# Score products ahead of value products within a group of the token mixer

### Which function is being tuned?

```
for i in range(S // Q_BLOCK):                 # 16 blocks of 128 queries
    z = q_i @ k[:end].T * scale               # "scores"
    mask = s_idx < t_idx
    log1m = where(mask, log_sigmoid(-z), 0)
    between = cumsum_from_right(log1m) - log1m
    attn = where(mask, exp(log_sigmoid(z) + between), 0)
    out_i = attn @ v[:end]                    # "values"
y = sigmoid(gate_A) * (conv_branch @ w_a) + sigmoid(gate_B) * (out @ w_b)
```

### What does the change do?

In TensorE's program the score products of a group now stand directly behind its turn, ahead of the value products. Nothing is added or taken away, and no other engine's program changes.

```
                         turn(h, t, r)
+                        ha, ta = ahead_of(h, t)
+                        scores(ha, ta, ahead_banks(h, t, r))
                         if t % 2 == 1 and r > 0:
                             values(h, t // 2, r - 1)
                         if t % 2 == 0 and r == 0 and t > 0:
                             values(h, t // 2 - 1, PAIR_GROUPS[t // 2 - 1] - 1)
-                        ha, ta = ahead_of(h, t)
-                        scores(ha, ta, ahead_banks(h, t, r))
                         fill(h, GR_BEFORE[t] + r)
```

### Where does the old version spend its time?

How to read it: one execution, slowest core, us unless ns; L and a number is a source line. 1 busy time by engine, 2 the same in 40 slices (tenths; PEclk the granted TensorE clock), 3 DMA queues, 4 the chain that set the end, 5 groups by cost and what they waited for, 6 DMA issues and landing times. The chain is left out here.

```text
span 2812.9 us, 36342 instructions
## 1 busy us (share of the span) xinstructions
PE 2510.5 (89%) x12521; PEld 2094.3 (74%) x12522; DVE 1479.9 (53%) x1894; ACT 1114.9 (40%) x1814; POOL 825.8 (29%) x707
## 2 busy tenths in 40 slices
PE   5999899999999999999968969983998999999970
PEld 4788678778888888888856758773887888888750
DVE  6122155656566656565632256765446544526636
ACT  2122144545454545454420012112456545536633
POOL 2111022542222223222202235455222222223236
PEclk9999899999999999999989989995999999999985
DMA  7699666776756584746456646423467655736835
GB/s 265 244 317 314 234 212 206 237 219 207 219 174 207 181 242 143 226 145 207 139 188 217 177 147 232 142 98 120 134 188 238 203 146 175 208 89 201 262 75 239
DMA packets 258778, 549.56 MB, mean 195 GB/s; under 512 B 23860, under 2 KB 93608, under 8 KB 258024
## 3 DMA queue, kind: packets, MB, share of 16 engines
q1 hardware_dynamic: 236072, 483.07, 51.9%
q0 software_dynamic: 15248, 46.62, 7.7%
q10 hardware_dynamic: 7344, 18.35, 1.7%
HBM read 394.94 MB, written 153.02 MB: 195 GB/s over the span
## 5 line engine op out<-in xcount | busy, mean ns | idle before, releaser
L92 PE MATMUL mx_acc<-u_u,mx_w_hi 128*128 128x512 f32 x1792 | 571.6, 400 | 1.5 <-DMA mx_w_lo<-halves 1.5
L701 POOL TENSOR_TENSOR mx_wt<-mx_wt,mx_rest 128x127 f32<-128x127 f32 (+15 forms) x128 | 271.3, 2120 | 743.3 <-DVE mx_rest L903 743.3
L92 PEld LDWEIGHTS mx_acc<-u_u,mx_w_hi 128*128 128x128 f32 x1792 | 326.2, 190 | 65.9 <-DMA mx_w_lo<-halves 1.9
L911 DVE TENSOR_TENSOR mx_wt_lo<-mx_p_t,mx_wt_hi 128x512 fp32r<-128x512 f32 (+2 forms) x320 | 192.2, 605 | 326.2 <-ACT mx_wt_hi L866 324.5
L92 PE MATMUL mx_acc<-u_u,mx_w_lo 128*128 128x512 f32 x896 | 353.0, 394 | 0.0
L866 ACT ACTIVATE mx_wt_hi<-mx_p_t 128x512 fp32r<-128x512 f32 (+2 forms) x320 | 170.8, 534 | 406.5 <-PE mx_p_t L753 360.5
L903 DVE TENSOR_TENSOR_SCAN mx_rest<-mx_rest,mx_zero 128x128 f32<-128x128 f32 (+15 forms) x128 | 314.2, 2455 | 8.6 <-ACT mx_wt L848 8.6
L92 PE MATMUL moe_p_gu<-moe_gu_hi,moe_x_hi 128*128 128x512 f32 x656 | 262.3, 400 | 15.1 <-DVE moe_gu_lo L1879 13.0
L92 PE MATMUL moe_p_gu<-moe_gu_hi,moe_x_lo 128*128 128x512 f32 x656 | 258.0, 393 | 0.0
L92 PE MATMUL moe_p_gu<-moe_gu_lo,moe_x_hi 128*128 128x512 f32 x656 | 257.8, 393 | 0.0
L847 ACT ACTIVATE mx_rest<-mx_p_z 128x512 f32<-128x512 f32 (+2 forms) x320 | 171.0, 534 | 100.1 <-PE mx_p_z L740 59.0
(11 more groups left out here) (244 smaller groups left out, 5168.2 us busy)
## 6 DMA issues: line engine op xcount, KB each, us to landing
mx_w_hi<-halves SPq DMA_DIRECT2D x98, 512.0 KB, 3.9
mx_w_lo<-halves SPq DMA_DIRECT2D x98, 512.0 KB, 5.3
keep_stay<-in_w_gate SPq DMA_DIRECT2D x64, 512.0 KB, 4.3
keep_stay<-in_w_up SPq DMA_DIRECT2D x64, 512.0 KB, 5.2
keep_stay<-in_w_down SPq DMA_DIRECT2D x32, 1024.0 KB, 6.8
u_saved<-u_u SPq DMA_DIRECT2D x4, 4096.0 KB, 19.6
mx_w_mod<-in_w_ada SPq DMA_DIRECT2D x64, 256.0 KB, 5.0
gate_t<-mx_g_out SPq DMA_DIRECT2D x64, 256.0 KB, 5.1
```

The source lines that it names most:

```text
L92: mm = pe.matmul(out, a, b, start=first and n == 0, stop=last and n == len(pairs) - 1, skip_group_check=True)
L701: pool.tensor_tensor(wt[:, t % 2, 0:w - 1], wt[:, t % 2, 0:w - 1], rest[:, t % 2, 1:w], ALU.mult).then_inc(m["weights_done"], 1)
L911: dve.tensor_tensor(wt_lo[:, first:first + k - j], p_t[:, n % TR, 0:(k - j) * P].rearrange("p (j t) -> p j t", t=P), f32(wt_hi[:, first:fi ...
```

### How fast was the old version?

| | |
|---|---|
| median of three runs | 2813.47 us |
| the profiled execution's own time | 2814.47 us |
| its span, first to last instruction | 2812.9 us |
| TensorE busy with products, of the span | 2510.5 us (89%) |
| TensorE busy with weight loads | 2094.3 us (74%) |
| VectorE, ScalarE, GpSimd busy | 1479.9, 1114.9, 825.8 us |
| mean granted TensorE clock | 0.949 |
| `mixer`, from its first turn to its last product | 340.9 to 1415 us |

### What was predicted before the run?

TensorE was taken as the bound, in flight 129.70 of 131.60 us a settled head. The terms 7 x 0.80 + 0.5 - 1.3 gave +4.8 us, so a median of 2818.3 us; range 2812.5 to 2824.5 (8 in 10).

### Did it help?

Change in run time: +0.22%.

Over 20 runs of each kernel the median went from 2813.09 to 2818.42 us, +5.3 us. The ratio is 1.0022, with a 95% interval of 1.0016 to 1.0028. The change makes the kernel slower by about 0.2%. The forecast was 2818.3 us.

The account below looks back on a forecast made before the run.

Parts of the forecast that it names:

- Group (2, 0): Scores delay `high` and its ring, so the turn of block 3 comes 0.80 us later in heads 2 to 8: 5.6 us.
- the waits for GpSimd's weights: Sign: TensorE's waits at turns grow from 16.0 to some 21 or 22 us, with about seven more waits.
- Not given back at (5, 0): The 0.88 us wait at the turn of (5, 0) keeps its length; rival that the ring catches up there: 2812.7, chance 0.22 together.
- Group (4, 0): `high` comes 0.52 us later, covered by VectorE's convolution with about 0.2 us left: cost 0; thin-cover rival 4.2 us, chance 0.10.
- The first head: In (2, 0) the value products now stand behind the wait for k: cost 0.5 us, bounds 0.3 and 1.0.
- The forecast of ScalarE's waits for value products: Sign: these waits of `high` grow by 0.80 and 0.52 us, from 46.0 to some 56 us.
- The gain at the value products of (13, 2): Scores in front cover the 0.11 us wait for `low` of (13, 1): gain 1.3 us over eight heads.
- The pace at the boundaries: 127 score-to-value boundaries: taken as 0 within -6 to +12 us; rival at 0.10 us each: 2831, chance 0.08.
- the forecast's own sign of a price at the boundaries: A settled head of another length than 132.3 us without a wait that explains it would show boundaries cost.
- The sum: Whole kernel: 7 x 0.80 + 0.5 - 1.3 = +4.8 us, median 2818.3 us, +0.17%.
- The clock: Rival: TensorE's clock falls behind the new gap in each head, 11 us more if all eight cost it: 2829; chance 0.10.
- The prediction's loss of 1.4 us behind the longest wait: In the second head, seven fill products came 0.2 us late each behind that wait, at granted clock 0.62.

Follow-up runs that it names:

- old order and the own place: Kernel before, old order everywhere, block 2's turned weights kept in places 8 to 10 of the buffer; 0.9991 of the kernel before.
- new order and the own place: Changed kernel with block 2's turned weights kept in places 8 to 10 instead of 0 to 2; 1.0001 of the kernel before.
- the larger dose: Changed kernel with one fill step (0.69 us) of group (2, 0) also ahead of the value products; 1.0038 of the kernel before, 2821.53 us.
- the failed fill: Kernel before with fill steps added in (3, 0), (12, 1), (14, 3), removed in (9, 1), (11, 1), (13, 1); 1.0107 of the kernel before.

### Why was the prediction right, and where it was off?

**Group (2, 0).** Held, in mechanism and size. Forecast: turn of block 3 at 0.87 us behind the fill; measured 0.88. Forecast 16.0 to 21 or 22 us in the waits for GpSimd's weights, seven more of them; measured 21.6 and seven, though the new ones show only 5.1 of the 5.6 us, as their brackets are 0.16 shorter than the gaps. Confirmed from four sides: (2, 0) alone does it, all others alone do not, it goes with the buffer place, and it grows one for one.

**Not given back at (5, 0).** Held: the wait there did not shrink. It is 0.96 instead of 0.88 us in the fifth head, with 0.95 in other heads of the kernel before.

**Group (4, 0).** Held: 0 us within the measurement, with 0.31 us of cover left where about 0.2 was forecast.

**The first head.** Mis-sized in part, and for the rest it can't be read. The turn of block 3 in the first head started 20.66 us after that of block 0 (341.16 to 361.82) instead of 19.61 (340.87 to 360.48). One part of that is in the rows:

```profile
355.42 0.48 PE L739 MATMUL mx_p_z<-mx_k_hi,mx_q 128*128 128x128 f32 x1 [5.64 <-DMA mx_k_lo<-qk_lo]
...
356.12 0.52 PE L774 MATMUL mx_p_o<-mx_wt_hi,mx_v 128*128 128x256 f32 x1
...
356.97 1.16 PE L92 MATMUL mx_acc<-u_u,mx_w_hi 128*128 128x512 f32 x2
```

k came at the same moment as in the earlier trace rows (355.42 beside 355.31), and the value products behind it ran at the low clock: 0.85 us (356.12 to 356.97) where the forecast took "the plain length", 0.50. The fill behind them took 4.85 us (to 361.82) instead of 4.46 (356.02 to 360.48), since TensorE stayed at the low level longer: 0.50 was granted from 355.40 to 361.00, in the kernel before from 355.30 to 359.50. That length is not the order's doing. The kernel with the old order and the own place stood at 0.50 from 356.40 to 361.90 and has 20.70 us from turn to turn; the one with the new order and the own place stood there from 354.40 to 358.30 and has 19.78. Over all runs of this study, the larger dose aside, the old order in (2, 0) gives 19.5 to 20.7 us and the new one 19.5 to 20.8, so one pair of traces does not size this term.

The forecast of ScalarE's waits for value products, 56 us, was too low. They are

```profile
ACT mx_wt_hi L866 <- PE mx_p_o L772: 62.9, 16, 10.0
```

and the longest, 10.0 us, is the first head's `high` (2.52 before), which now waits through the transfer of k with the value products. The forecast had said that the value products come to stand behind that transfer and left `high` out of its figure.

**The gain at the value products of (13, 2).** Held, in mechanism and size, but it does not show in the length of a head. From the first transpose to the first fill product that group took 1.98 us before (988.83 in the earlier trace rows to 990.81) and 1.85 after:

```profile
990.81 0.62 PE L92 MATMUL mx_acc<-u_u,mx_w_hi 128*128 128x512 f32 x2
```

```profile
992.39 0.60 PE L753 MATMUL mx_p_t<-keep_ident,mx_wt 128*128 128x128 f32 x4
...
994.24 0.63 PE L92 MATMUL mx_acc<-u_u,mx_w_hi 128*128 128x512 f32 x2
```

(The first fence is the kernel before, the second the changed one.) It is as much in every head but the second, where the wait fell from 1.4 to 0.9 us as forecast, so the term of 1.3 us is right.

**The pace at the boundaries.** This step failed. It was taken as 0 within -6 to +12 us, on the nearest rows, and is 0.14 to 0.16 us a head, some 1.2 us in all. That is why the head with the new order in all groups but (2, 0) has 131.55 us beside 131.60, and not 0.11 less, and why a settled head of the changed kernel has 132.42 us where 132.3 was forecast: the forecast's own sign of a price at the boundaries, a length without a wait, at a small size.

**The sum.** With the measured terms it is 5.6 for (2, 0), less 1.3 for (13, 2), and 1.2 for the boundaries: +5.5 us without the first head. The stage grew by 5.5 us and the median by 5.3. That these agree so well is partly luck, as is the forecast's +4.8: it left out 1.2 us at the boundaries, and the first two heads vary by more than that between executions. From its turn (1, 0) to that of the second head the first head took 140.51 us in the kernel before, 141.57 and 144.55 in two others with the old order in (2, 0). What is firm is the settled part: heads four to seven are each 0.76 to 0.89 us longer.

**The clock.** The rival did not occur: the settled heads are at 1.00 in the changed kernel, and at 1.00 with gaps of 1.57 us. Behind the wait of 3.40 us in the failed fill the clock was 0.68 for 2.8 us. The Trainium skill ("TensorE: Matmul & The Clock Gate", section "HAM oscillation") says that TensorE is throttled again over such a wait and starts cold behind it; the trace agrees for this one. The prediction held the rule against the seven new gaps too, but the waits for transfers that the section describes are several times as long, and behind none of the seven did the clock fall. The prediction's loss of 1.4 us behind the longest wait ("0.2 us late each") stood there without a row of its own; what its rows give is 0.62 granted over 4.30 us.

### What carries over to other kernels?

In an order written out by hand, look for an instruction of another engine that waits for work of the same step, and ask what is placed ahead of that work: its whole length enters the ring if the ring has no slack, however busy and however well covered the engines look. Before moving work, compare two times at each turn of the ring, when the data is ready and when the engine is free; here they were 0.07 us apart in one group of forty, and that group was the main part of the result. Independent filler can be put where the engine is known to wait (it won 0.7% here), but first list what the end of each piece of it triggers on the other engines.

### What did the hardware show that I had not expected?

VectorE's copy of two columns took 2.63 us, where it takes 0.17 with GpSimd idle, while GpSimd's multiplication of 1791 columns was running, and ended within 0.03 us of it (990.78 and 990.75). It did so in all eight heads of that kernel. The Trainium skill ("Advanced Engine Details and Errata", section "VectorE Performance Modes") says that GpSimd and some VectorE instructions block each other at a shared port of the memory; the trace agrees for this copy. The copy is not alone in this. Line 963, a step of the modulation sum, takes 0.74 or 0.75 us when `weigh` is idle (355.64, nine such rows in the kernel before). In all 47 rows that start while `weigh` is at work it ends 0.54 to 0.56 us behind the end of `weigh`, however long that is, as here with `weigh` ending at 911.72 and line 963 at 912.27:

```profile
910.18 1.54 POOL L701 TENSOR_TENSOR mx_wt<-mx_wt,mx_rest 128x767 f32<-128x767 f32 x1 [5.47 <-DVE mx_rest L903]
...
911.13 1.14 DVE L963 SCALAR_TENSOR_TENSOR mx_m_sum<-mx_w_mod,keep_csilu,mx_m_sum 128x512 f32<-128x512 f32 x1
```

`low` is not held: 512 columns take 0.66 to 0.69 us beside `weigh` and without it.

The score products behind transposes take the extra that the value products had there before (898.33 to 898.65 for the first two, 0.32 us, where the pair of 512 columns at 986.31 in the earlier trace rows took 0.23), so what comes second behind transposes pays about 0.09 us, scores as well as values. Not every change of kind does: the 0.23 at 986.31 stands behind value products.

From the fourth head on the mixer repeats to a tenth of a microsecond a head and better: the waits of 0.88 us at the turn of block 3 differ by 0.01 us over seven heads and between two kernels, while the first two heads vary by some us and the stages behind `mixer` by 5 to 6 us between executions of the same program text. For a change of 0.2% the length of a settled head and of a single group was the better instrument.
